# The last norm of a decoder step: gains multiplied in per slot, tiles turned by token tile, root applied in the copy, ten stores

## The edit

The gains are multiplied into `X3` in place by ScalarE, slot by slot, behind each square in the last group. `xn2`, the spread of the root and the scaling on VectorE are gone for this norm. TensorE turns the slots of `X3` without the root, in ten halves: one token tile and 8 slots, that is 1024 columns, in two banks of PSUM. Two of them are turned ahead of the last slot, one and a half around the column sums (now in bank 7). ScalarE and VectorE take the halves in turn and apply the root as a scale per partition (here: per token) in the copy from PSUM. SP stores every half by itself. VectorE adds the square of the slot before ahead of its wait for the product, and no longer at the end of the round.

```diff
 N_DOWN = NQ * KT
+N_HALF = 10
+SUM_BANK = (None, 4, 7)
...
         ss1 = at("ss1", spare_at, [P, NT])
-        spread2 = at("spread2", spare_at, [P, 5, P])
         in_k = Place(spare_at)
...
         hraw_b = in_f("hraw_b", [P, 2, NT])
-        xn2 = in_f("xn2", [P, 4, NT])
         sq2 = in_f("sq2", [P, 2, NT])
...
-            return (spread, spread1, spread2)[m]
+            return (spread, spread1)[m]
...
                               ust[b * DT:(b + 1) * DT, n % 2, :]).then_inc(u_out[n % 2], 16)
+        def row_half(n):
+            t, h = ((0, 0), (1, 0), (0, 1), (1, 1), (2, 0), (3, 0), (2, 1), (3, 1), (4, 0), (4, 1))[n]
+            return t, slice(h * (D // 2), (h + 1) * (D // 2)), (0, 4, 2, 6, 0, 4, 2, 6, 0, 4)[n]
+        def half_banks(n):
+            t, _, b = row_half(n)
+            return PS[0:ROWS[t], b:b + 2, :].rearrange("p a n -> p (a n)")
...
-            for q in range(4):
-                sp.wait_ge(y_copied_act, 4 * q + 4)
-                sp.wait_ge(y_copied_dve, 4 * q + 4)
-                cols = slice(q * 512, (q + 1) * 512)
-                sp.dma_start(y_prompt[0].rearrange("(t p) d -> p t d", p=P)[:, :, cols], yrow[:, 0:4, cols]
-                             ).then_inc(stored, 16)
-                sp.dma_start(y_sample.rearrange("b t d -> (b t) d")[:, cols], yrow[0:NS, 4, cols]
-                             ).then_inc(stored, 16)
-            sp.wait_ge(stored, 128)
+            for n in range(N_HALF):
+                t, cols, _ = row_half(n)
+                sp.wait_ge(y_copied_dve if n % 2 else y_copied_act, n // 2 + 1)
+                dst = y_prompt[0, t * P:(t + 1) * P, cols] if t < 4 else y_sample.rearrange("b t d -> (b t) d")[:, cols]
+                sp.dma_start(dst, yrow[0:ROWS[t], t, cols]).then_inc(stored, 16)
+            sp.wait_ge(stored, 16 * N_HALF)
             sp.wait_ge(state_out, 16)
...
                 for t in range(5):
-                    last = nc.tensor.matmul(PS[0:ROWS[t], 4, t:t + 1], ss[:, t * P:t * P + ROWS[t]], ones[:, 0:1],
+                    last = nc.tensor.matmul(PS[0:ROWS[t], SUM_BANK[m], t:t + 1], ss[:, t * P:t * P + ROWS[t]], ones[:, 0:1],
                                             start=True, stop=True)
...
                 last.then_inc(prod_done, 1)
+            def turn_rows(n, a, b):
+                t, cols, _ = row_half(n)
+                for f in range(a, b):
+                    k = cols.start // P + f
+                    pe.wait_ge(xn_ready, 2 * KT + k + 1)
+                    last = nc.tensor.transpose(half_banks(n)[:, f * P:(f + 1) * P], X3[:, k, t * P:t * P + ROWS[t]], ident)
+                if b == KT // 2:
+                    last.then_inc(y_turned, 1)
+            pe.wait_ge(down_read, N_DOWN - 1)
+            turn_rows(0, 0, 8)
+            turn_rows(1, 0, 8)
+            pe.wait_ge(down_read, N_DOWN)
+            turn_rows(2, 0, 7)
+            turn_rows(3, 0, 4)
             column_sums(2)
-            spread_rstd(2)
-            for f in range(KT):
-                pe.wait_ge(xn_ready, 2 * KT + f + 1)
-                if f >= 2:
-                    pe.wait_ge(y_copied_act, f - 1)
-                    pe.wait_ge(y_copied_dve, f - 1)
-                for k in range(5):
-                    last = nc.tensor.transpose(PS[0:ROWS[k], 2 * (f % 2) + k // 4, (k % 4) * P:(k % 4 + 1) * P],
-                                               xn2[:, f % 4, k * P:k * P + ROWS[k]], ident)
-                last.then_inc(y_turned, 1)
+            turn_rows(2, 7, 8)
+            pe.wait_ge(inv_ready, 3)
+            turn_rows(3, 4, 8)
+            for n in range(4, N_HALF):
+                pe.wait_ge(y_copied_dve if n % 2 else y_copied_act, (n - 4) // 2 + 1)
+                turn_rows(n, 0, 8)
...
                     square(2, o)
+                    act.wait_ge(sq_ready, KT + o + 1)
+                    nc.scalar.activation(X3[:, o, :], X3[:, o, :], ACT.Copy, scale=gains[:, 2, o:o + 1]
+                                         ).then_inc(xn_ready, 1)
             root(2)
-            for g in range(KT):
-                act.wait_ge(y_turned, g + 1)
-                nc.scalar.activation(yrow[:, 0:4, g * P:(g + 1) * P],
-                                     PS[:, 2 * (g % 2), :].rearrange("p (a d) -> p a d", a=4), ACT.Copy
+            act.wait_ge(rstd_ready, 3)
+            for n in range(0, N_HALF, 2):
+                t, cols, _ = row_half(n)
+                act.wait_ge(y_turned, n + 1)
+                nc.scalar.activation(yrow[0:ROWS[t], t, cols], half_banks(n), ACT.Copy, scale=stats[0:ROWS[t], t:t + 1]
                                      ).then_inc(y_copied_act, 1)
...
                     dve.wait_ge(col_summed, m)
-                    link(v.tensor_scalar(stats[:, 0:4], PS[:, 4, 0:4], 1.0 / D, EPS, ALU.mult, ALU.add))
-                    link(v.tensor_scalar(stats[0:NS, 4:5], PS[0:NS, 4, 4:5], 1.0 / D, EPS, ALU.mult, ALU.add))
+                    sums = PS[:, SUM_BANK[m], :]
+                    link(v.tensor_scalar(stats[:, 0:4], sums[:, 0:4], 1.0 / D, EPS, ALU.mult, ALU.add))
+                    link(v.tensor_scalar(stats[0:NS, 4:5], sums[0:NS, 4:5], 1.0 / D, EPS, ALU.mult, ALU.add))
                 v.reciprocal(stats[:, 0:5], stats[:, 0:5]).then_inc(inv_ready, 1)
                 dve.wait_ge(rstd_ready, m + 1)
+                if m == 2:
+                    for n in range(1, N_HALF, 2):
+                        t, cols, _ = row_half(n)
+                        dve.wait_ge(y_turned, n + 1)
+                        v.tensor_scalar(yrow[0:ROWS[t], t, cols], half_banks(n), stats[0:ROWS[t], t:t + 1], None, ALU.mult
+                                        ).then_inc(y_copied_dve, 1)
+                    return
                 for t in range(5):
...
                     if f >= 4:
-                        if m < 2:
-                            dve.wait_ge(*low_of(m, f - 4))
-                        else:
-                            dve.wait_ge(y_turned, f - 3)
-                    out, x = (xn2, X3) if m else (xn0, XT)
-                    v.scalar_tensor_tensor(out=out[:, f % 4, :], in0=x[:, f, :], scalar=gains[:, m, f:f + 1],
+                        dve.wait_ge(*low_of(m, f - 4))
+                    v.scalar_tensor_tensor(out=xn0[:, f % 4, :], in0=XT[:, f, :], scalar=gains[:, m, f:f + 1],
                                            in1=rstd, op0=ALU.mult, op1=ALU.mult).then_inc(xn_ready, 1)
...
                         scaled(f + 2)
-                    if m < 2 and by_dve(f):
+                    if by_dve(f):
                         dve.wait_ge(norm_high, KT * m + f + 1)
                         v.tensor_tensor(HL[:, f, :], xn0[:, f % 4, :], HH[:, f, :].bitcast(F32), ALU.subtract
                                         ).then_inc(norm_low[1], 1)
-                    if m == 2:
-                        dve.wait_ge(y_turned, f + 1)
-                        v.tensor_copy(yrow[0:NS, 4, f * P:(f + 1) * P], PS[0:NS, 2 * (f % 2) + 1, 0:P]
-                                      ).then_inc(y_copied_dve, 1)
...
                 q, o = divmod(t, KT)
+                if q == NQ - 1 and o:
+                    add_square(2, o - 1)
                 dve.wait_ge(prod_done, MADE + t + 1)
...
                     hidden_low(SPAN * (q + 1) + o)
-                if q == NQ - 1 and o:
-                    add_square(2, o - 1)
             add_square(2, KT - 1)
```

## The program it belongs to

```python
def rmsnorm(x, g):
    xf = x.astype(jnp.float32)
    y = xf * lax.rsqrt(jnp.mean(xf * xf, axis=-1, keepdims=True) + EPS)
    return (y * g.astype(jnp.float32)).astype(x.dtype)

def block(x, ...):
...
    h2 = rmsnorm(x, g_ffn)
    x = x + (jax.nn.silu(h2 @ w_gate) * (h2 @ w_up)) @ w_down
    return x, k, v, ki, pool_state

def reference(...):
...
    y_prompt = rmsnorm(xp, g_final)      # (1, 512, 2048)
    y_sample = rmsnorm(xs, g_final)      # (8, 8, 2048)
```

## The kernel as it stood

| what | us |
|---|---|
| time, median of 3 runs | 3022.4 (3010.74 to 3024.52) |
| time of the profiled execution | 3025.72 |
| its span | 3023.9 |
| PE busy over the span | 2927.2 (97%) |
| ACT busy over the span | 941.7 (31%) |
| last down product, end of its matmuls | about 2992.1 |
| first column sum | 2996.01 |
| root ready | about 2999.03 |
| first and last store of the result issued | 3008.19 and 3019.04 |

### Its profile

How to read it: one execution, slowest core, us unless ns; L and a number is a source line. 1 busy time by engine, 2 the same in 40 slices (tenths; PEclk the granted TensorE clock), 3 DMA queues, 4 the chain that set the end, 5 groups by cost and what they waited for, 6 DMA issues and landing times.

```text
span 3023.9 us, 58367 instructions
## 1 busy us (share of the span) xinstructions
PE 2927.2 (97%) x23629; PEld 2771.8 (92%) x23629; DVE 1782.2 (59%) x2363; ACT 941.7 (31%) x1344; POOL 363.7 (12%) x149
## 2 busy tenths in 40 slices
PE   6999899999999998999899999999999999999998
PEld 5999369999967776999899999999999999999997
DVE  5555349789654444115877777777777742323345
ACT  4222212211144444223433333333333421212122
POOL 4333323333300001332000000000000000000000
PEclk8999999999999999999999999999999999999998
DMA  6322233333389999631333233233232253334432
GB/s 215 82 72 70 77 81 95 105 96 90 100 310 405 401 402 350 194 107 48 120 100 119 99 103 115 99 121 104 92 125 99 90 152 103 113 98 120 126 102 82
DMA packets 401594, 421.93 MB, mean 140 GB/s; under 512 B 12200, under 2 KB 351513, under 8 KB 399441
## 3 DMA queue, kind: packets, MB, share of 16 engines
q1 hardware_dynamic: 386949, 407.89, 41.1%
q10 hardware_dynamic: 12436, 7.62, 0.8%
q0 software_dynamic: 2048, 4.20, 0.5%
HBM read 384.83 MB, written 35.06 MB: 139 GB/s over the span
## 4 chain that ended last, share of the span: by engine, by line
PE 79%; DMA 3%; DVE 2%; SPq 1%; issue 1%; ACT 0%; DVEq 0%; ACTq 0%
PE PS L1268 32%; PE PS L829 20%; PE PS L1298 18%; DMA kpage<-in_cache_k 3%; PE PS L1091 3%; PE PS L1118 1%; PE PS L1152 1%; PE PS L1112 0%; PE PS L1176 0%; PE PS L1079 0%; DVE MC L2236 0%; PE PS L1058 0%; PE PS L1132 0%; SPq L603 0%; PE PS L993 0%
## 5 line engine op out<-in xcount | busy, mean ns | idle before, releaser
L1268 PE MATMUL PS<-MC,hl 128*128 128x288 f32 x7392 | 988.1, 296 | 5.9 <-DVE hl L2142 4.3
L1268 PEld LDWEIGHTS PS<-MC,hl 128*128 128x128 f32 x7392 | 986.8, 189 | 6.8 <-DVE hl L2142 4.7
L1298 PE MATMUL PS<-GHL,w2hl 128*128 128x288 f32 x4224 | 565.4, 296 | 3.0 <-DVE GHL L2336 3.0
L1298 PEld LDWEIGHTS PS<-GHL,w2hl 128*128 128x128 f32 x4224 | 564.8, 189 | 3.5 <-DVE GHL L2336 3.5
L829 PE MATMUL PS<-HH,wh 128*128 128x288 f32 (+1 forms) x2112 | 463.5, 301 | 15.6 <-DVE HL L1822 5.3
L829 PE MATMUL PS<-HH,wl 128*128 128x288 f32 (+1 forms) x2112 | 455.2, 297 | 0.0
L829 PE MATMUL PS<-HL,wh 128*128 128x288 f32 (+1 forms) x2112 | 454.7, 297 | 0.0
L1600 ACT ACTIVATE hl<-fraw 128x1024 fp32r<-128x1024 f32 x264 | 280.0, 1061 | 465.7 <-PE PS L1268 350.1
L754 POOL TENSOR_TENSOR wl<-raw,wh 128x2048 fp32r<-128x2048 f32 x66 | 303.6, 4600 | 615.7 <-ACT wh L1324 602.5
L2142 DVE TENSOR_TENSOR hl<-fraw,hl 128x1024 fp32r<-128x1024 f32 x264 | 327.0, 1239 | 77.7 <-ACT hl L1600 72.0
L829 PEld LDWEIGHTS PS<-HH,wh 128*128 128x128 f32 (+1 forms) x2112 | 340.9, 189 | 26.2 <-issue 9.7
(11 more groups left out here) (207 smaller groups left out, 2389.8 us busy)
## 6 DMA issues: line engine op xcount, KB each, us to landing
kpage<-in_cache_k SPq DMA_DIRECT2D x128, 512.0 KB, 7.6
vpage<-in_cache_v SPq DMA_DIRECT2D x128, 512.0 KB, 7.3
raw<-in_w_in SPq DMA_DIRECT2D x50, 1024.0 KB, 5.6
fraw<-in_w_gate SPq DMA_DIRECT2D x22, 2048.0 KB, 8.0
fraw<-in_w_up SPq DMA_DIRECT2D x22, 2048.0 KB, 8.0
w2raw<-in_w_down SPq DMA_DIRECT2D x64, 704.0 KB, 4.8
raw<-in_w_out SPq DMA_DIRECT2D x16, 1024.0 KB, 6.0
h_keep<-sg SPq DMA_DIRECT2D x22, 576.0 KB, 2.8
```

Source lines behind the costliest of these rows:

```text
L1268: last = nc.tensor.matmul(out, weights[:, w, k * P:(k + 1) * P], MC[i][:, h, k, :], start=(i in (0, 1, 3, 4) and k == 0 and w + h == 0), s ...
L1298: last = nc.tensor.matmul(pair(t)[:, n, :], w2hl[t % 2][:, w, f * P:(f + 1) * P], GHL[q % 2][:, h, f, n * HALF:(n + 1) * HALF], start=(f = ...
```

## Measured

The edit hardly moved the run time (-0.26%).

The changed kernel takes 3014.61 us (median of 12 runs, 3011.95 to 3017.15), the kernel before on the same chips 3022.71 us (12 runs, 3010.74 to 3026.36). The ratio is 0.9974 with a 95% interval of 0.9965 to 0.9983: 5.1 to 10.6 us less. The profiled execution took 3012.18 us, its span is 3010.4 us.

What follows compares the result with a forecast made beforehand. The stores' bytes were taken to bound the end: first store at 2999.7, data 1 us later, 12.2 us of transfer and 0.6 us of closing give 3013.5; predicted 3012 us, range 3004 to 3018 us.

Steps and rivals of the forecast that it cites:

- Where the change acts: Only the last 32 us, behind the last down product, can change; up to the root the same chain remains.
- The first store 8 us earlier: Between root and first store: spread, sixteen scaled tiles and their transposes go; first stores issued near 3000.2 instead of 3008.2.
- a half us from the clock: At the column sums: TensorE's clock may stay at 2.4 GHz, bringing them forward about 1 us; half of it counted.
- The copy of 1024 columns: Straight after the root: copying a half estimated at 1.2 us, scaled from 0.60 us for 512 columns.
- The end goes over to the stores: At the end: 4.72 MB of stores set the time; copies end near 3007, ahead of the data.
- Eight transposes: Feeding the copies: six groups of eight at about 1 us each, from 19 matmuls in 2.44 us of busy TensorE.
- 12.2 us of transfer: At the stores: 4.72 MB at the 380 to 395 GB/s of full slices; at present about 14 us.
- 1 us up to the first data: Behind the first store's issue at 2999.7: data start 1 us later.
- 0.6 us of closing: Behind the transfer of the stores: 0.6 us of closing until the end at 3013.5.
- Ten stores that don't overlap, 14 us more: Rival at the one queue: nine of ten stores pay 1 us start and 0.6 us closing again; end near 3026 us.
- 10.4 us forecast: Whole kernel: end at 3013.5, some 10.4 us less, or 0.34%.

## Looking back

### Why the prediction was right

**The main cause.** The kernel took 3014.61 us instead of 3022.71. The tail, from the first addition behind the last down product to the end, got 10.0 us shorter (31.8 to 21.8 us), for the most part because the first store is issued 8.9 us earlier in it, 7.18 us after its start instead of 16.10. Of these, 8.0 us are what stood between the root and the first store: 9.16 us for spreading the root by TensorE, scaling slots on VectorE one by one, turning them and collecting whole quarters; 1.17 us now, one copy of a half turned beforehand. The other 0.9 us are the column sums (2.17 to 1.26 us). The last 1.1 us come behind the first store, 15.7 us before and 14.6 us after. With only the eight stores by quarters put back, 7.7 of the 10.0 us were lost again, as a quarter over all token tiles waits for nine of the ten copies: the short way behind the root pays because the stores can begin with it. With all tiles turned behind the column sums instead, 3.0 of the 10.0 us were lost, the clock's share at the sums among them: the other 7.0 us do without the early turning. TensorE's clock had a measured share of 0.9 us, at the sums; behind the root the estimate from the trace before gives it 2.4 us at most, if it were at 2.4 GHz all through, and in the changed kernel it was not (0.55 from 2996 to 2999 us).

**Where the change acts: right.** The prediction said that only the tail can change and that the work in its first part, up to the root, stays. The additions, square and its sum lead to the column sums 3.9 us after the start of the tail, before (2992.09 to 2996.01) and after (2988.63 to 2992.53).

**The first store 8 us earlier, and a half us from the clock: right, a little small.** The first store was forecast 7.6 us after the products; 7.18 us were measured. The clock gave the whole 0.9 us at the sums, where half of 1 us was counted. The copy of 1024 columns, forecast at 1.2 us by scaling one of 512, took 1.11 us on ScalarE and 1.28 us on VectorE. TensorE turned tiles in 3.3 of the 3.9 us (1.91 and 1.42 us) ahead of the sums, and its granted clock was 1.00 in the sums; with these tiles turned afterwards it idled for 3.9 us, and the clock was 0.50. Here, then, the work ahead of the sums held the clock. The Trainium skill, page "TensorE: Matmul & The Clock Gate", section "What's actually happening", says the same: "the default state is throttled, and activity releases the throttle".

**The end goes over to the stores: right.** The prediction said that the bytes of the stores would set the end, with the copies done ahead of the data. Halving the bytes shortened the tail from 21.8 to 17.8 us with all copies kept; ending the copies 3.6 us earlier, by leaving most transposes of the last six halves out, left it at 21.7 us. Copies were expected to end near 3007 us, 15 us after the products, and ended at 15.7 us. Eight transposes were counted at about 1 us; the last 48 took 7.13 us, 1.19 us for eight, as the clock fell in their middle. That cost the copies time and the end none.

**12.2 us of transfer, 13.8 us from the first store to the end: 0.8 us too small.** The forecast was 1 us up to the first data, 12.2 us of transfer and 0.6 us of closing. In DMA rates by slices of 0.1 us, the changed kernel took 0.8 us (first data at 2996.6 us), 12.7 us (last data at 3009.3) and 1.1 us, together 14.6 us. Two errors in the transfer partly cancel. The full slices are faster than the 380 to 395 GB/s that the sum went by, 392 to 427 GB/s. The rows are 4 KB now, where they were 2 KB; with half of each store, cut the same way but in rows of 2 KB, no slice of 0.75 us was above 382 GB/s. That speaks for the longer rows as the reason, but doesn't settle it: the eight stores by quarters, in rows of 2 KB too, reached 411 GB/s in one slice. But the last four slices run at 322, 211, 205 and 141 GB/s, where the stores of the sample tile with 64 rows are at the end of the queue, and the sum had no such term. That these 64 rows are why the end is slow was not tried apart. The trace with the eight stores by quarters speaks for it: there a store of 64 rows follows each quarter, and the rate falls to 204, 240 and 280 GB/s three times in the middle, the first time near 3007 us, though the next quarter's store had been issued by 3005.3 us. The Trainium skill, page "DMA: Bandwidth & Descriptors", section "Where 436 GB/s comes from", names 435 GB/s as the ceiling of the ports and about 358 GB/s, half of a stack that two cores share, as what binds traffic with HBM. The first agrees with slices of 392 to 427 GB/s. The second doesn't bind here: these stores go to HBM from the one core that works, and pass it; the measurement decides.

**Ten stores that don't overlap, 14 us more: did not come.** The prediction's strongest way to the other side was that each store on the one queue pays its own start and end. From 2997.0 to 3006.8 us no slice of the DMA rates is under 392 GB/s.

**The size: 10.4 us forecast, 8.1 us in the medians (5.1 to 10.6 by the interval), 10.0 us in the tail.** The tail was thus forecast within 0.4 us, in part by luck: the first store came 0.4 us sooner than forecast and the way from it to the end was 0.8 us longer. The other 1.9 us, between 10.0 us in the tail and 8.1 us in the medians, don't lie in the tail of these two traces, and that of the changed kernel repeats within 0.1 us. Over eight traces the tail starts anywhere from 2988.63 to 2992.09 us, with no change in the work ahead, apart from the gains on ScalarE and the place of the squares' addition on VectorE in the last group of products; the kernel before and the same kernel with added transposes behind its last product start theirs 2.8 us apart (2992.09 and 2989.28). In the last group the distance between slots stays 8.8 us (2979.83 to 2988.63 after, 2983.28 to 2992.09 before), so this costs nothing that is seen. Whether 1.9 us are scatter of the medians or something of the change was not settled; the interval of the ratio holds 10.0 us.

### What to carry to other kernels

When a factor per row is known only at the very end, move everything that doesn't need it (here the gains and the first transposes) ahead of it and apply it in the last copy; what counted here is the time from the factor to the first store, since the bytes of the output must leave behind it. Cut the output so that the first store needs one copy only, and then count bytes over rate: once that is longer than the copies, faster copies or transposes bring nothing (ending the copies 3.6 us earlier left this tail at 21.7 us). In a program that is bound by matmuls elsewhere, such a tail is worth its own length: a third of the tail was 0.3% of the time, and it is read from the tail in the trace, as runs differ by more than that ahead of it.

### What the runs showed that was not expected

The clock fell in the middle of the changed tail, 0.55 from 2996 to 2999 us, though TensorE had 48 transposes at hand from 2995.84 on; ahead of them it had been busy for 0.86 us of the two from 2994 to 2996. With the stores by quarters, and the same transposes, it was 1.00 from 2996 to 2999 and the 48 transposes took 5.46 us instead of 7.13. The fall repeats: 0.55 again in the second run of the changed kernel. It is not the stores that bring it: with half of each store written, the clock was at 0.50 from 2998.0 to 2998.7 us already, ahead of the first store at 2998.71. What makes the difference wasn't found; it cost nothing, as the stores set the end.

A granted clock of 0.50 rose to 1.00 while only transposes ran: with all of them behind the column sums it was 0.50 from 2996 to 2999, 0.51 from 2999 to 3002 and 1.00 from 3002 to 3005.

Stores that are all ready within 1 us didn't leave faster when they were cut across the token tiles: with the eight stores by quarters put back, the first was issued at 3002.95 and the end was at 3019.5 us, 16.5 us, against 14.6 us for ten stores with rows of 4 KB. They had rows of 2 KB, and a store of 64 rows behind each quarter, where the rate fell to 204, 240 and 280 GB/s.
